# Raw rows for the first three tiles of two conditioned FFNs, rows and activations at multiples of 128 columns

**Profiler page.** One profiled execution on the slowest core, in us unless ns is written; L12 is line 12 of the kernel. 1 busy time (PEld: TensorE's weight loads), 2 busy tenths in 40 slices (PEclk: granted clock), 3 DMA queues, 4 the chain that ended last, 5 costly groups with the idle time before them and its releaser, 6 DMA issues.

```text
span 2932.2 us, 37006 instructions
## 1 busy us (share of the span) xinstructions
PE 2859.3 (98%) x14358; PEld 2396.9 (82%) x14358; DVE 1732.3 (59%) x2590; ACT 1184.9 (40%) x1784; POOL 33.6 (1%) x67
## 2 busy tenths in 40 slices
PE   8999889999999998999999999999999999999999
PEld 6998789999999966777888876578888765688887
DVE  5756747754774454446536558866355488765463
ACT  4225534321333374434424345653233455643231
POOL 0000000000000000000000010000000010000000
PEclk9999999999999999999999999999999999999999
DMA  7530023433342210012223231122322221123223
GB/s 288 194 115 30 1 69 118 134 126 105 116 136 70 64 62 29 1 62 84 100 90 101 94 111 65 36 73 94 101 94 100 98 90 48 44 97 106 85 99 103
DMA packets 74350, 266.17 MB, mean 91 GB/s; under 512 B 8912, under 2 KB 12496, under 8 KB 72896
## 3 DMA queue, kind: packets, MB, share of 16 engines
q1 hardware_dynamic: 71136, 255.48, 26.1%
q0 software_dynamic: 3040, 8.33, 0.8%
HBM read 253.55 MB, written 2.10 MB: 87 GB/s over the span
## 4 chain that ended last, share of the span: by engine, by line
PE 87%; DVE 5%; issue 4%; ACT 3%; DMA 0%; SPq 0%; ACTq 0%; DVEq 0%
PE psum L681 75%; DVE arena L1751 2%; ACT temps L1269 2%; DVE row_stats L1751 2%; PE psum L1006 2%; PE psum L1214 1%; PE psum L1152 1%; PE psum L1014 1%; PE psum L1034 1%; ACT arena L1269 1%; PE psum L823 0%; PE psum L1084 0%; PE psum L1134 0%; DVE square_sum L1751 0%; DVE temps L1751 0%
## 5 line engine op out<-in xcount | busy, mean ns | idle before, releaser
L681 PE MATMUL psum<-arena_r,w_hi 128*128 128x512 f32 (+2 forms) x7688 | 2085.4, 370 | 13.4 <-DVE arena_r L1751 11.3
L681 PEld LDWEIGHTS psum<-arena_r,w_hi 128*128 128x128 f32 x7688 | 1391.4, 188 | 242.2 <-issue 71.8
L681 PE MATMUL psum<-arena_r,w_lo 128*128 128x512 f32 (+3 forms) x3844 | 1265.1, 366 | 0.0
L681 PEld LDWEIGHTS psum<-arena_r,w_lo 128*128 128x128 f32 x3844 | 709.5, 188 | 86.9
L1751 DVE TENSOR_TENSOR w_lo<-w_raw,w_hi 128x1024 fp32r<-128x1024 f32 (+4 forms) x383 | 456.3, 1191 | 530.1 <-ACT w_hi L1269 528.5
L1269 ACT ACTIVATE w_hi<-w_raw 128x1024 fp32r<-128x1024 f32 (+4 forms) x383 | 393.7, 1029 | 578.0 <-DMA w_raw<-in_weights 577.9
L1751 DVE SCALAR_TENSOR_TENSOR temps<-psum,vectors,temps 128x511 f32<-128x511 f32 (+1 forms) x264 | 162.0, 655 | 62.5 <-ACT temps L1269 60.3
L1269 ACT ACTIVATE temps<-temps 128x512 f32<-128x512 f32 (+2 forms) x202 | 132.3, 657 | 140.1 <-DVE temps L1751 137.9
L1269 ACT ACTIVATE arena<-psum 128x768 f32<-128x768 f32 (+1 forms) x126 | 90.9, 727 | 175.1 <-PE psum L681 63.1
L1269 ACT ACTIVATE arena_r<-temps 128x512 fp32r<-128x512 f32 (+1 forms) x103 | 70.7, 686 | 152.9 <-DVE temps L1751 152.9
L1751 DVE TENSOR_TENSOR arena_r<-temps,arena_r 128x512 fp32r<-128x512 f32 (+1 forms) x103 | 78.1, 759 | 77.2 <-ACT arena_r L1269 77.2
(11 more groups left out here) (193 smaller groups left out, 2025.8 us busy)
## 6 DMA issues: line engine op xcount, KB each, us to landing
w_raw<-in_weights SPq DMA_DIRECT2D x259, 512.0 KB, 3.3
w_raw<-in_weights SPq DMA_DIRECT2D x64, 704.0 KB, 4.0
arena<-in_ada SPq DMA_DIRECT2D x56, 512.0 KB, 3.5
modulation_weights<-in_ada SPq DMA_DIRECT2D x24, 512.0 KB, 3.5
arena<-in_ada_first SPq DMA_DIRECT2D x8, 1024.0 KB, 19.4
w_raw<-in_weights SPq DMA_DIRECT2D x32, 256.0 KB, 2.7
modulation_weights<-arena POOLq DMA_DIRECT2D x60, 128.0 KB, 1.9
X<-in_xt SPq DMA_DIRECT2D x8, 384.0 KB, 7.3
```

The costliest lines, as they stand in the source:

```text
L681: last = mm(lin_at(t, segs, slots, upper)[:, s:s + m], w[:, c], x(k, s, m), start=(k == 0 and a == 0), stop=(k == n_k - 1 and a == 2))
```

**Old kernel.**

| what | value |
|---|---|
| median of three runs | 2936.52 us (2935.86 to 2936.7) |
| profiled execution, its own time | 2934.0 us |
| its span | 2932.2 us |
| TensorE (PE) busy | 2859.3 us, 98% of the span |
| its weight loads (PEld), overlapping | 2396.9 us, 82% |
| VectorE (DVE) busy | 1732.3 us, 59% |
| ScalarE (ACT) busy | 1184.9 us, 40% |
| mean TensorE clock granted | 0.994 |
| TensorE's part of the chain that ended last | 87% |

**Reference program.**

```python
def rmsnorm(x, g):
    return x * rsqrt(mean(x * x, axis=-1) + EPS) * g

def modulate(x, g, shift, scale):
    return rmsnorm(x, g) * (1 + scale[..., None, :]) + shift[..., None, :]

def conv_ffn(h, w_up, conv_w, conv_b, w_down):       # w_up 1024 x 5632, w_down 2816 x 1024
    u = depthwise_conv3(h @ w_up, conv_w, conv_b)
    a, g = split(u, 2, axis=-1)
    return (silu(g) * a) @ w_down

x = x + g2 * conv_ffn(modulate(x, norm_ffn[i], sh2, sc2), ffn_w_up[i], ...)
```

**Patch.** The last residual ahead of each conditioned FFN also writes raw rows (x times the gain, split) and two columns with the shift for each row. The first three up tiles are formed from these rows; the norm's sum is taken inside the first of them, behind its seventh row. VectorE multiplies the three results by the inverse root as it copies them out of PSUM, between the rows of the norm, and ScalarE adds the shift's product, which came out of the two columns. All later tiles use the normed rows as before. Normed rows, raw rows and activations lie at new places, each a multiple of 128 columns (the raw rows of the wide down projection excepted, 770 columns apart); the activations of the second block's FFNs move along. Weights of the first tiles are split up to three tiles ahead. Cut to its core:

```diff
-        ACT0 = 12320
+        WIDE_ACT, NORMAL, DOWN, RAW_WIDE = in_two(0, NT, 14, 18560), in_two(10752, NT, 10, 24704), in_two(10752, WIDE, 10, 24704), in_two(0, 896, 12, 18560)
+        def act_row(j, nt):
+            return WIDE_ACT(j) if nt == NT else 11264 + j * NX
+        UP_ROWS = {ALL: raw_rows(lambda k, lo: RAW_WIDE(8 * lo + k), NX, NT, 48, 1),
+                   ONLY_X: raw_rows(lambda k, lo: 22528 + (8 * lo + k) * 640, None, NX, 144, 3)}
 ...
 # TensorE, ffn
-                a_hi = lambda k, a, n: r_(ACT0 + k * nt + a, n)
-                a_lo = lambda k, a, n: r_(ACT0 + FH * nt + k * nt + a, n)
+                a_hi = lambda k, a, n: r_(act_row(k, nt) + a, n)
+                a_lo = lambda k, a, n: r_(act_row(FH + k, nt) + a, n)
 ...
-                    norm_sum(segs)
-                    linear(2, segs, hi, lo, "free_v", 4, progress("h_done", 8))
+                    shifted, rows = SHIFTED if segs is ALL else SHIFTED_X, UP_ROWS[segs]
+                    linear(1, shifted, raw_of(rows, 0), raw_of(rows, 1), "free_v", 4, progress("raw_done", 8),
+                           between=lambda k: norm_sum(segs, raw_sum(segs)) if k == 6 else None)
+                    linear(1, shifted, raw_of(rows, 0), raw_of(rows, 1), "free_v", 4)
+                    linear(1, shifted, raw_of(rows, 0), raw_of(rows, 1), "free_v", 4)
+                    base = C.n["up_taken"]
+                    C.n["up_taken"] += FIRST_RAW
+                    for n, count in enumerate((0, 1, 2, 3) if segs is ALL else (0, 0, 3, 3)):
+                        freed = (sems["up_taken"], base + count) if count else ()
+                        linear(1, segs, hi, lo, "free_v", 4, progress("h_done", 8) if n == 0 else None, upper=upper, freed=freed)
 ...
 # ScalarE, up_norm in place of norm
+                    if k in (2, 5, 7):
+                        split_to(t + {2: 3, 5: 4, 7: 5}[k])
 ...
 # ScalarE, ffn_up
+                        if kind == 1 and half == 0 and i < 3:
+                            split_to(t + 3)
 ...
+                            elif half == 0 and 2 * i + part < FIRST_RAW:
+                                src = raw_taken_to(segs, 2 * i + part)
+                                act.wait_ge(*C.next("up_taken"))
 ...
+                                for s in segs:
+                                    of = raw_shift(2 * i + part)
+                                    step(src[:, s[0]:s[1]], src[:, s[0]:s[1]], ACT.Identity, "act_own",
+                                         bias=of[:, 1:2] if s is SEG_C else of[:, 0:1])
 ...
 # VectorE, up_norm in place of norm
+                def taken(j):
+                    src = raw_tile(segs, j)
+                    dve.wait_ge(sems["lin_done"], t + j + 1)
+                    step(cp, "dve_own", raw_shift(j), src[:, nt:nt + 2])
+                    step(tt, "up_taken", halves(raw_taken_to(segs, j)), halves(src[:, 0:nt]), halves(T[:, 2, 0:nt]), ALU.mult)
 ...
+                    if k == 2:
+                        taken(0)
+                        split_to(t + 3)
                     if k == 3:
-                        split_to(t + 2)
+                        taken(1)
+                split_to(t + 4)
+                taken(2)
+                split_to(t + 5)
 ...
-            residual(ALL, mod_col(0, 16), True, 3)
+            residual(ALL, mod_col(0, 16), True, 3, UP_ROWS[ALL])
 ...
-            residual(ONLY_X, mod_col(1, 16), True, 4)
+            residual(ONLY_X, mod_col(1, 16), True, 4, UP_ROWS[ONLY_X])
```

More of the change, by code:

```diff
@@ L23 @@
 SHIFTED, SHIFTED_X = ((0, WIDE),), ((0, NX + 2),)
+FIRST_RAW = 3
 EPS = 1e-6
@@ L373, in lin_at @@
         def lin_at(t, segs, slots, upper=0):
+            if segs in (SHIFTED, SHIFTED_X) and slots == 4:
+                return raw_tile(ALL if segs is SHIFTED else ONLY_X, t - FFN_T[segs is SHIFTED_X])
             if segs is SHIFTED or segs is SHIFTED_X:
@@ L416, in build @@
         MIX_BLOCKS, FFN_BLOCKS, FFN_LEAD = 32, 48, 4
-        C_ROWS, MIX0 = (28672, 29216), 24576
+        C_ROWS, MIX0 = (28672, 29696), 24576
         def ada_block(b):
@@ L426, in build, with in_two @@
         V0, W0, QK0, R0, W2_0, Z1_0 = 18432, 0, 12288, 24576, 30720, 31744
-        ACT0 = 12320
[L430 to L441, removed]
+        def in_two(at, pitch, first, then):
+            return lambda j: at + j * pitch if j < first else then + (j - first) * pitch
@@ new lines, in build, with raw_rows @@
+        WIDE_ACT, NORMAL, DOWN, RAW_WIDE = in_two(0, NT, 14, 18560), in_two(10752, NT, 10, 24704), in_two(10752, WIDE, 10, 24704), in_two(0, 896, 12, 18560)
+        def act_row(j, nt):
+            return WIDE_ACT(j) if nt == NT else 11264 + j * NX
+        def raw_rows(at, c_at, shift_at, mod, gain):
+            return dict(part=lambda k, lo, s: r_(at(k, lo) + (0 if s is SEG_X else c_at), seg_n(s)),
+                        row=lambda k, lo: lambda a, n: r_(at(k, lo) + a, n),
+                        shift=lambda k, lo: r_(at(k, lo) + shift_at, 2),
+                        mod=lambda k: MOD[:, mod + 2 * k:mod + 2 * k + 2] if c_at else MOD[:, mod + 2 * k:mod + 2 * k + 1].broadcast_to([P, 2]),
+                        gain=lambda k, s: GAIN[:, (2 * gain + (s is SEG_C)) * 8 + k:(2 * gain + (s is SEG_C)) * 8 + k + 1])
@@ new lines, in build, with later_rows, raw_of @@
+        DOWN_ROWS = raw_rows(lambda k, lo: DOWN(8 * lo + k), NX + 2, NX, 96, 2)
+        UP_ROWS = {ALL: raw_rows(lambda k, lo: RAW_WIDE(8 * lo + k), NX, NT, 48, 1),
+                   ONLY_X: raw_rows(lambda k, lo: 22528 + (8 * lo + k) * 640, None, NX, 144, 3)}
+        def later_rows(gain):
+            return dict(part=lambda k, lo, s: r_(RAW0 + 8 * lo * NX + k * NX, NX), shift=None, gain=lambda k, s: gain(k))
+        def raw_of(rows, lo):
+            return lambda k, a, n: rows["row"](k, lo)(a, n)
@@ new lines, in wide_of, with raw_sum, raw_tile, raw_taken_to @@
+        def wide_of(lo):
+            return lambda k, a=0, n=NT: r_(NORMAL(8 * lo + k) + a, n)
+        def raw_sum(segs):
+            return pair(0) if segs is ALL else PS[:, 7, :]
+        def raw_tile(segs, j):
+            if segs is ALL:
+                a = (FFN_T[0] + j) % 4 * 1024 + 128
+                return PSF[:, a:a + WIDE]
+            return PSF[:, j * 1024 + 256:j * 1024 + 258 + NX]
+        def raw_taken_to(segs, j):
+            return (T[:, 4], T[:, 5], SQSUM)[j][:, 0:width(segs)]
@@ L442, in build, with raw_shift, up_at @@
+        def raw_shift(j):
+            return ST[:, 48 + 2 * j:50 + 2 * j]
+        def up_at(t, segs):
+            return lin_at(t, segs, 4, 4 if segs is ONLY_X and t < FFN_T[1] + 60 else 0)
+        CN0, LC0, QN0, QR0, MK0, MV0, KPE0, PT0 = 3072, 18560, 12288, 10240, 16384, 22528, 28672, 29440
         CNQ0 = PT0
@@ L458, in build @@
             state_done upd o_done o_taken sq_made on_made ot_done gated u_made silu_made prod_made act_hi act_ready
-            tail_sum tail_rs tail_made rot_in0 rot_in1 kpe_in rope_made down_taken shift_hi lat_sq lat_sum kpe_squared cn_done kpe_made
+            tail_sum tail_rs tail_made rot_in0 rot_in1 kpe_in rope_made down_taken up_taken lat_sq lat_sum kpe_squared cn_done kpe_made
             nm_made e_made p_made tp_done pt_made pv_done y_hi y_done od_made
@@ L549, in window @@
             return max(0, q - 1), min(3, q + 1) - max(0, q - 1) + 1
-        def down_gain(k, s):
-            a = (2 * 2 + (0 if s is SEG_X else 1)) * 8 + k
-            return GAIN[:, a:a + 1]
         block = ctx.enter_context(nc.Block())
@@ L660, in _, with linear @@
             mm = pe.matmul
-            def linear(n, segs, hi, lo, free, slots, ready=None, between=None, upper=0, inside=None):
+            def linear(n, segs, hi, lo, free, slots, ready=None, between=None, upper=0, inside=None, freed=None):
                 tiles = range(C.n["lin_done"], C.n["lin_done"] + n)
@@ L668, in linear @@
                         pe.wait_ge(sems["w_lo"], t + 1)
-                    wait(pe, C.at(free, lag=slots - 1))
+                    wait(pe, C.at(free, lag=slots - 1) if freed is None else freed or None)
                     C.n[free] += 1
@@ L898, in ffn @@
                 nt = width(segs)
-                hi, lo = (raw_hi, raw_lo) if raw else (hi_of(nt), lo_of(nt))
-                a_hi = lambda k, a, n: r_(ACT0 + k * nt + a, n)
-                a_lo = lambda k, a, n: r_(ACT0 + FH * nt + k * nt + a, n)
+                hi, lo = (raw_hi, raw_lo) if raw else (wide_of(0), wide_of(1)) if segs is ALL else (hi_of(nt), lo_of(nt))
+                a_hi = lambda k, a, n: r_(act_row(k, nt) + a, n)
+                a_lo = lambda k, a, n: r_(act_row(FH + k, nt) + a, n)
+                upper = 4 if segs is ONLY_X and not raw else 0
                 if raw:
@@ L904, in ffn @@
                 else:
-                    norm_sum(segs)
-                    linear(2, segs, hi, lo, "free_v", 4, progress("h_done", 8))
+                    shifted, rows = SHIFTED if segs is ALL else SHIFTED_X, UP_ROWS[segs]
```

(133 more changed lines are left out.)

**Forecast.** The prediction took TensorE to bound the kernel. Gains of 18 us from the raw-row start and 11.6 us from placement, less costs of about 1.5 and 3 us, net 25 us, gave 2911 us, range 2902 to 2922.

**After the run.** The kernel now needs 0.6% less time.

| | time, us | ratio to the kernel before, 95% interval |
|---|---|---|
| kernel before | 2936.19 | |
| changed kernel | 2918.40 (2917.84 to 2918.78) | 0.994 (0.9923 to 0.9958) |

What follows compares the result with a forecast made beforehand.

Steps and rivals of the forecast that it cites:

- Starting from raw rows takes idle time and slow clock off the path, 18 us: Start of both conditioned FFNs: raw rows let the first tile start at once, hiding sum, root and norm; gain 18 us.
- Activations at multiples of 128 columns are worth 11.6 us: Down tiles of the FFNs: if place makes them slower than up tiles, aligned activations give back 11.6 us.
- New waits cost about 3 us, for VectorE is late and tile 7's PSUM bank comes free barely in time: First tiles of conditioned FFNs: VectorE's rows, rootings and splits outlast TensorE's three tiles, delaying tile 7's bank; about 3 us.
- The slow clock behind a wait: Start of both conditioned FFNs: first sum passes and matmuls after the idle run at lower clock, estimated 5 us over both.
- Narrow raw tiles in halves cost about 1.5 us: Narrow conditioned FFN: three shifted tiles in halves of 256 and 258 columns cost about 1.5 us.
- The strongest slower case: Conditioned FFNs: TensorE waits some 18 us each for banks and split weights, placement does nothing; about 2943 us; slower 0.03.

**Why the prediction was right in its direction and large in its size.**

The time fell by 17.8 us; 25 were forecast. The main cause of the measured outcome is two gains, 17.0 us from starting at raw rows and 13.5 us from rows at multiples of 128 columns, of which a held-up load queue took 14 back; read by stage, these add up to 16.4 of the 17.8 us. With the modulation loads one place later in that queue, and nothing else changed, the kernel took 2904.2 us instead of 2918.4.

- *Starting from raw rows takes idle time and slow clock off the path, 18 us.* Right. Against the kernel before with only the place of its activations changed, the wide FFN falls from 626.68 to 615.44 us once the queue no longer holds weights back, 11.2 us, and the narrow one from 417.04 to 411.24, 5.8 us: 17.0 us net of what the raw tiles cost. The narrow FFN shows its part in the changed kernel itself; the wide one does not, for the reason two points on.
- *Activations at multiples of 128 columns are worth 11.6 us.* Right in kind, 2 us small. Moving the activations alone took the kernel from 2935.18 to 2921.52 us; by stages 2.8 + 3.6 + 2 x 3.53 = 13.5 us. The size was missed in the reading of the pace. The forecast took 5.6 ns for a 512-column matmul from counts in a stretch of 90 and one of 40 us, and such a count includes the matmuls that cross the ends, which weighs more in the shorter stretch. From start to start the down tiles fell from 233.3 to 226.7 ns, the pace of the up tiles; 528 times 6.7 ns is the 3.5 us that each 512-column FFN gained.
- *New waits cost about 3 us, for VectorE is late and tile 7's PSUM bank comes free barely in time.* This step failed, in place and in size. No wait for a bank of those tiles shows. TensorE waited 9.6 us in the wide FFN for low weight parts, and the stage lost 14.1 us with what came behind the waits. VectorE was not busy then: ahead of the first of these low parts it idled 5.98 us for ScalarE, which idled 8.29 us for the weights, whose load stood in the queue behind a modulation load that waited for VectorE's use of an earlier block. So VectorE did trail, but its lateness reached TensorE through the queue. That use ended at 480.5 us (479.2 before), and the held weight load went out at 480.91; in the kernel before it went out at 479.58, nearly the same moment. What moved was TensorE: it came to that tile at about 484.5 us instead of 494.6 (before, the first two tiles ended at 453.0 us, and five tiles of 8.32 us make 494.6). The low part that had been ready at 487.2 us, some 7 us ahead of its tile, now came 3.2 us late, the next 0.5 and the one after it 5.9. Putting the modulation loads one weight tile later in the changed kernel removed all three waits; doing it in the kernel before moved nothing (2934.28 against 2935.18 us). So it is the meeting of the two that costs, not the order of the loads by itself.
- *The slow clock behind a wait.* The forecast counted what it gave back at the old gaps, not that a new wait brings it again. Of the 14.1 us, 9.6 are waits. Behind the wait of 5.91 us the mean granted clock is 0.53, and eighteen matmuls took 5.6 us (512.70 to 518.32) where three times 1.04 us is their full pace, so 2.5 us more; behind the first wait, of 3.17 us, it is 0.59, and twelve took 1.4 us more (487.77 to 491.26). Behind the wait of 0.50 us it stayed at 1.00. The Trainium skill, "TensorE: Matmul & The Clock Gate", section "HAM oscillation — how this bites in real kernels", describes waits for data that send the array back to its lower clock, so that the work behind each starts slow; the trace agrees, with 1.65 us for four matmuls right after the wait and 0.85 later.
- *Narrow raw tiles in halves cost about 1.5 us.* Close: six matmuls of 256 and 258 columns take 0.72 us (1329.95 to 1330.67), so 5.76 us a tile against 5.44 at 226.7 ns, 1.0 us for three.

The strongest slower case, in which VectorE falls so far behind that TensorE loses 18 us per FFN to banks and late weights and placement does nothing, did not come true. Late weights cost 14.1 us in one FFN, by way of the queue, and nothing in the other, where no modulation loads stand between the weights; and placement did count, so the kernel stayed faster. Its time of about 2943 us was also added up wrongly: 36 us lost and 18 gained, without the 11.6 us of placement, make about 2955.

**What to carry to other kernels.**

When TensorE is made to arrive earlier at a tile, ask of each of its inputs when it was last issued and what that issue waits for: here, a load that stood in a queue behind one that waited for another engine went out at that engine's time (480.91 us, behind a use that ended at 480.5), and the slack that had hidden this was gone. A wait put down to the engine that made the operand last is followed back until something is found that was not idle; here the name was VectorE, and the cause three steps away in the order of the loads. And read the pace of stages that should be alike, from start to start rather than by counts in stretches of different length: the slower one may be slow only for where its rows lie.

**What the runs showed of the hardware.**

- Rows 32 columns off a multiple of 128 cost 233.3 ns from start to start against 226.7 for a 512-column matmul, and 176.0 against 173.3 at 384 columns, at the same granted clock of 1.00. Only the offsets 32 and 0 (four-byte columns) were tried, and the reason is not shown.
- An aligned start is not all of it: the wide raw tiles, whose rows start at multiples of 128 and whose second half is 386 columns wide, run six matmuls in 1.06 us (443.70 to 444.76), 176.7 ns each, as slow as rows 32 columns off. No run tells whether the 386 columns or something else makes this.
- The Trainium skill, "TensorE: Matmul & The Clock Gate", section "Wait — 56ns, not 53.3ns?", gives 215.7 ns from start to start at 512 columns and the full clock. Here aligned rows run at 226.7 (1637.92 to 1644.72 with only the place of the activations changed), so this kernel's matmuls pay more, and the measurement decides.
